# Chunk scores of a gated linear attention: query columns as stationary operand, one raw copy, four transposes, one mask

**Profile.** How to read it: one execution, slowest core, us unless ns; L and a number is a source line. 1 busy time by engine, 2 the same in 40 slices (tenths; PEclk the granted TensorE clock), 3 DMA queues, 4 the chain that set the end, 5 groups by cost and what they waited for, 6 DMA issues and landing times.

```text
span 856.9 us, 12639 instructions
## 1 busy us (share of the span) xinstructions
PE 825.3 (96%) x5143; PEld 748.4 (87%) x5143; DVE 498.2 (58%) x786; ACT 444.8 (52%) x652; POOL 239.4 (28%) x104
## 2 busy tenths in 40 slices
PE   7898999999999999999989999999999999999996
PEld 5797789999999999999987878779888988988975
DVE  6989533222222111257563654578799698788985
ACT  4657725343434443465523233356677478577663
POOL 4000025776875974969620000000000000000000
PEclk9997799999999999999999999999999999999999
DMA  9519026435535635545476003288799789879801
GB/s 368 130 50 63 8 98 252 148 127 175 200 140 177 216 99 197 190 157 208 160 244 240 1 27 120 107 319 308 256 348 338 264 296 352 300 255 356 291 1 52
DMA packets 39755, 163.62 MB, mean 191 GB/s; under 512 B 12616, under 2 KB 13912, under 8 KB 32144
## 3 DMA queue, kind: packets, MB, share of 16 engines
q1 hardware_dynamic: 31184, 152.19, 49.8%
q0 software_dynamic: 2528, 9.06, 2.9%
q10 hardware_dynamic: 5984, 1.54, 2.4%
HBM read 156.56 MB, written 6.22 MB: 190 GB/s over the span
## 4 chain that ended last, share of the span: by engine, by line
PE 62%; POOL 14%; issue 12%; DVE 9%; ACT 3%; POOLq 0%; DVEq 0%; ACTq 0%
POOL w_lo L557 14%; PE pair L1696 6%; PE pair L2117 6%; PE pair L2112 5%; PE pair L2113 5%; PE pair L1664 4%; PE pair L1666 4%; PE pair L1665 4%; PE pair L2158 3%; PE pair L2162 3%; PE pair L2159 3%; DVE m_lo L1028 2%; PE pair L2095 2%; PE pair L2178 2%; PE pair L1953 2%
## 5 line engine op out<-in xcount | busy, mean ns | idle before, releaser
L557 POOL TENSOR_TENSOR w_lo<-ring,w_hi 128x2048 fp32r<-128x2048 f32 (+1 forms) x72 | 218.7, 3063 | 113.9 <-ACT w_hi L735 113.9
L1028 DVE TENSOR_TENSOR m_lo<-ring,m_hi 128x1792 fp32r<-128x1792 f32 (+1 forms) x120 | 195.3, 1649 | 37.4 <-ACT m_hi L864 35.9
L864 ACT CAST m_hi<-ring 128x1792 fp32r<-128x1792 f32 (+1 forms) x120 | 166.2, 1396 | 75.1 <-PE pair L2117 56.0
L1664 PE MATMUL pair<-x_hi,w_hi 128*128 128x280 f32 x544 | 159.8, 294 | 1.3 <-POOL w_lo L557 1.2
L1666 PE MATMUL pair<-x_hi,w_lo 128*128 128x280 f32 x544 | 158.2, 291 | 0.0
L1665 PE MATMUL pair<-x_lo,w_hi 128*128 128x280 f32 x544 | 158.2, 291 | 0.0
L735 ACT CAST w_hi<-ring 128x2048 fp32r<-128x2048 f32 x45 | 85.8, 1907 | 63.3 <-PE pair L1666 63.3
L1664 PEld LDWEIGHTS pair<-x_hi,w_hi 128*128 128x128 f32 x544 | 102.3, 188 | 2.7 <-issue 0.9
L1665 PEld LDWEIGHTS pair<-x_lo,w_hi 128*128 128x128 f32 x544 | 102.2, 188 | 0.1
L1666 PEld LDWEIGHTS pair<-x_hi,w_lo 128*128 128x128 f32 x544 | 102.0, 187 | 0.0
L2112 PE MATMUL pair<-m_hi,xg_hi 128*128 128x448 f32 x256 | 95.2, 372 | 0.9 <-ACT xg_lo L899 0.9
(11 more groups left out here) (367 smaller groups left out, 1378.5 us busy)
## 6 DMA issues: line engine op xcount, KB each, us to landing
ring<-in_main SPq DMA_DIRECT2D x58, 1024.0 KB, 4.9
ring<-in_up SPq DMA_DIRECT2D x64, 896.0 KB, 5.2
ring<-in_down SPq DMA_DIRECT2D x56, 512.0 KB, 5.1
work<-in_sgla POOLq DMA_DIRECT2D x8, 512.0 KB, 5.3
out_glas<-work POOLq DMA_DIRECT2D x8, 512.0 KB, 3.9
xT<-in_xT SPq DMA_DIRECT2D x1, 1120.0 KB, 5.3
out_yT<-xn ACTq DMA_DIRECT2D x4, 132.0 KB, 1.8
out_yT<-xn SPq DMA_DIRECT2D x4, 132.0 KB, 1.8
```

The lines of the kernel that those rows point to most:

```text
L557: last = nc.gpsimd.tensor_tensor(w_lo[i % 3][:, t, :], ring[:, i % RAW, :].rearrange("p (t m) -> p t m", m=P)[:, t, :], w_hi[i % 3][:, t, ...
L864: nc.scalar.copy(m_hi[n % NHI][:, 0:size], ringf[:, at_:at_ + size]).then_inc(hi_ready, 1)
L1028: v.tensor_tensor(m_lo[:, at_:at_ + size], ringf[:, at_:at_ + size], m_hi[n % NHI][:, 0:size].bitcast(F32), ALU.subtract).then_inc(lo_read ...
L1664: mm(out, wh, hi, start=start, stop=False)
```

**Old kernel.**

- time, median of 3 runs: 859.04 us
- the profiled execution's own time: 858.73 us
- its span in the trace: 856.9 us
- busy in the span: TensorE matmuls (PE): 825.3 us, 96%
- weight loads (PEld): 748.4 us, 87%
- VectorE (DVE): 498.2 us, 58%
- ScalarE (ACT): 444.8 us, 52%
- GpSimd (POOL): 239.4 us, 28%
- the chain that ended last: PE, POOL, issue, DVE, ACT: 62%, 14%, 12%, 9%, 3%
- scores before (L1953), 128 records of matmuls: 452.3 to 484.7 us from the span's start

**Computes.**

```python
def step(S, inp):
    qc, kc, vc, gc = inp
    bc = jnp.cumsum(gc, axis=2)
    diff = bc[:, :, :, None, :] - bc[:, :, None, :, :]
    decay = jnp.where(causal, jnp.exp(jnp.where(causal, diff, 0.0)), 0.0)
    att = jnp.einsum('bhtk,bhsk,bhtsk->bhts', qc, kc, decay)
    o = (jnp.einsum('bhtk,bhkv->bhtv', qc * jnp.exp(bc), S)
         + jnp.einsum('bhts,bhsv->bhtv', att, vc))
    blast = bc[:, :, -1:, :]
    S = (jnp.exp(blast[:, :, 0, :, None]) * S
         + jnp.einsum('bhsk,bhsv->bhkv', kc * jnp.exp(blast - bc), vc))
    return S, o
```

**Patch.** The operands of the scores change places: the 17 columns of a query sub-block are the stationary operand and the keys of that sub-block (17 to 68 columns) the moving one, without repeats. The result of sub-block i lands on PSUM partitions 32i to 32i+16, in four column groups of the array; queries are now on the partitions and keys on the columns. ScalarE copies all 113 partitions raw to SBUF (`att_raw`), TensorE turns them by one transpose a head, and VectorE masks the whole chunk in one operation. The two copies of ScalarE share one semaphore. The turned scores lie in the PSUM half that also takes the keys' rows. Once, ahead of the first chunk, VectorE sets the PSUM region of the scores to zero, and the memset of `attS` goes.

```diff
+QR = 32 * (NSUB - 1) + SUB
...
+        def values_at(c):
+            return 2 * c + 2 if c else 1
+        def scores_at(c):
+            return 2 * c + 1 if c else 2
...
+            def raw_scores(c):
+                act.wait_ge(att_done, 2 * c + 1)
+                nc.scalar.copy(att_raw, pairs[2][0:QR, 1, 0:H * CH]).then_inc(raw_copied, 1)
...
             values_as_rows(0)
+            raw_scores(0)
...
                     nc.scalar.activation(sq_chunk(c), o_chunk(oT, c), ACT.Square).then_inc(osq_ready, 1)
+                    raw_scores(c + 1)
                     values_as_rows(c + 1)
...
-            link(v.memset(attS, 0.0))
 
             def mask_scores(c):
                 if c >= 2:
                     dve.wait_ge(o_done, c - 1)
-                dve.wait_ge(att_done, c + 1)
-                for i in range(NSUB):
-                    w = SUB * (i + 1)
-                    a = pairs[2][0:w, 1, 0:H * CH].rearrange("p (h t) -> p h t", h=H)[:, :, SUB * i:w]
-                    m = bc(cst[0:w, C_MASK + SUB * i:C_MASK + w].unsqueeze(1), [w, H, SUB])
-                    v.tensor_tensor(attS[0:w, c % 2, :, SUB * i:w], a, m, ALU.mult).then_inc(att_copied, 1)
+                dve.wait_ge(att_done, 2 * c + 2)
+                a = pairs[2][0:CH, 0, 0:H * P].rearrange("p (h n t) -> p h n t", h=H, t=32)[:, :, :, 0:SUB]
+                m = bc(cst[0:CH, C_MASK:C_MASK + CH].unsqueeze(1), [CH, H, CH])
+                v.tensor_tensor(attS[:, c % 2].rearrange("p h (n t) -> p h n t", t=SUB), a,
+                                m.rearrange("p h (n t) -> p h n t", t=SUB), ALU.mult).then_inc(att_copied, 1)
...
+            dve.wait_ge(so_copied, 1)
+            v.memset(pairs[2][0:QR, 1, 0:H * CH], 0.0).then_inc(att_copied, 1)
+            keys_as_rows(0)
             mask_scores(0)
-            keys_as_rows(0)
...
             def scores(c):
                 if c == 0:
                     pe.wait_ge(dec_ready, NSUB + 1)
+                    pe.wait_ge(att_copied, 1)
                 else:
-                    pe.wait_ge(att_copied, NSUB * c)
+                    pe.wait_ge(raw_copied, scores_at(c - 1))
                 for h in range(H):
                     for i in range(NSUB):
                         w = SUB * (i + 1)
-                        at_ = h * CH + SUB * i
-                        q = qd[:, h, c * CH + SUB * i:c * CH + w]
-                        r = min(2 * i + 2, 6)
-                        last = mm(pairs[2][0:w, 1, at_:at_ + r * SUB].rearrange("p (r t) -> p r t", r=r),
-                                  kd[i][:, h, c * w:(c + 1) * w], bc(q.unsqueeze(1), [P, r, SUB]), start=True, stop=True)
+                        first = c * CH + SUB * i
+                        last = mm(pairs[2][32 * i:32 * i + SUB, 1, h * CH:h * CH + w], qd[:, h, first:first + SUB],
+                                  kd[i][:, h, c * w:(c + 1) * w], start=True, stop=True)
+                last.then_inc(att_done, 1)
+
+            def turn_scores(c):
+                pe.wait_ge(raw_copied, scores_at(c))
+                pe.wait_ge(ktr_copied, c + 1 if c == 0 else c)
+                for h in range(H):
+                    last = nc.tensor.transpose(pairs[2][0:CH, 0, h * P:h * P + QR], att_raw[:, h * CH:(h + 1) * CH],
+                                               ident[0:QR, 0:QR])
                 last.then_inc(att_done, 1)
...
             def key_rows(c):
                 if c:
-                    pe.wait_ge(ktr_copied, c)
+                    pe.wait_ge(att_copied, c + 2)
...
             scores(0)
+            turn_scores(0)
             pe.wait_ge(q_copied, 24)
             for c in range(NCH):
                 chunk_output(c)
                 if c + 1 < NCH:
                     scores(c + 1)
                     value_rows(c + 1)
+                    turn_scores(c + 1)
                 if c + 1 < NCH:
                     state_update(c)
                     key_rows(c + 1)
```

More of the change, by code:

```diff
@@ L237, in sq_chunk @@
             return v.rearrange("p (h c t) -> p h c t", h=H, c=VC)
+        def values_at(c):
+            return 2 * c + 2 if c else 1
+        def scores_at(c):
+            return 2 * c + 1 if c else 2
+        att_raw = nc.alloc_sbuf_tensor_at("att_raw", [P, H * CH], F32,
+                                          offset=where["ring"] + 4 * (ROLL + 2 * NSQ + 2 * NSUM))[0:QR]
         def sum_chunk(ap, c):
@@ L364, in build @@
         dec_arg, dec_exp, dec_ready = sem("dec_arg"), sem("dec_exp"), sem("dec_ready")
-        vtr_done, vtr_copied, ktr_done, ktr_copied = (sem(n) for n in ("vtr_done", "vtr_copied", "ktr_done", "ktr_copied"))
+        vtr_done, raw_copied, ktr_done, ktr_copied = (sem(n) for n in ("vtr_done", "raw_copied", "ktr_done", "ktr_copied"))
         att_done, att_copied, o_done, o_copied, kv_done, S_ready = (
@@ L833, in values_as_rows @@
                     last = nc.scalar.copy(vtok[c % 2][:, u * 512:(u + 1) * 512], pairs[0][0:CH, u, :])
-                last.then_inc(vtr_copied, 1)
+                last.then_inc(raw_copied, 1)
             values_as_rows(0)
+            raw_scores(0)
             def root(out, src):
@@ L1958, in value_rows @@
                 if c:
-                    pe.wait_ge(vtr_copied, c)
+                    pe.wait_ge(raw_copied, values_at(c - 1))
                 if c >= 2:
@@ L1977, in chunk_output @@
             def chunk_output(c):
-                pe.wait_ge(att_copied, NSUB * (c + 1))
-                pe.wait_ge(vtr_copied, c + 1)
+                pe.wait_ge(att_copied, c + 2)
+                pe.wait_ge(raw_copied, values_at(c))
                 if c:
@@ L2015, in _ @@
                     pe.wait_ge(osq_ready, 2 * (c + 1))
-                    pe.wait_ge(vtr_copied, c + 2)
+                    pe.wait_ge(raw_copied, values_at(c + 1))
                     n = H * CH if c else NSUM
```

**After the run.** Change in run time: -0.93%.

The changed kernel takes 851.28 us (median of 4 runs, 849.92 to 851.76) against 859.52 us (4 runs, 858.96 to 860.90) for the kernel before in the same comparison. The ratio is 0.9907, 95% interval 0.9891 to 0.9923. The profiled executions took 858.73 and 851.66 us, with spans of 856.9 and 849.9 us; the 7.0 us between the spans is what the traces can account for, while the medians lie 8.2 us apart and single runs of the kernel before 1.9 us.

The account below looks back on a forecast made before the run. TensorE was taken to bound the changed stretch: 1.7 - 0.44 - 0.1, about 1.2 us a chunk, 3.5 us for three chunks, plus about 0.7 for the first, sum 4.2 us; predicted 854.8 us, 80% between 852.3 and 858.2.

Parts of the forecast that it names:

- 60 ns a record, 1.9 us a chunk for the new scores: New score products on TensorE: estimated from the router's 67 ns records, 1.7 us a chunk less than before.
- TensorE bounds the stretch, so what the scores lose comes off the end: Scores, 3.62 us a chunk, then values' transposes without a gap: nothing hides behind another engine, so savings count chunk by chunk.
- the four new transposes of a chunk cost about 0.44 us: Added on TensorE behind the values' transposes: four transposes a chunk, as long as the keys' four, 0.44 us.
- ScalarE's raw copy of the scores is hidden behind the values' transposes: ScalarE copies raw scores in about 0.35 us while TensorE does the values' transposes, 0.87 us, so the copy is hidden.
- the single mask lies beside the state products: After the new transposes in each chunk, the one mask runs beside the state products; 0.1 us allowed.
- 0.7 us for the first chunk: First chunk, nothing to hide behind: copy, transposes and mask some 1.8 us against 0.83 before; gain 1.7 - 1.0, about 0.7 us.
- The way to the other side, the clock: Thinner products might halve the clock: four times 2.3 us more, about 864 us; slower by over 0.2% given 0.10.

**Why the prediction was right in direction and wrong in size.**

The forecast was 854.8 us, 4.2 us of gain, with a range from 852.3 to 858.2. The measured time was 851.28 us, below the range.

**The main cause.** The gain comes from the score products themselves: at the full clock they fell from 3.53 to 0.60 us a chunk, 110 to 19 ns for each of 32 records. Taking the change apart in steps, third chunk, each read from the start of the scores to the start of the next products:

| kernel | scores, us | ns a record | step |
|---|---|---|---|
| before | 3.53 | 110 | |
| before, repeated columns left out | 2.46 | 77 | 1.07 |
| the same, products of one stationary width in a row | 1.56 | 49 | 0.90 |
| queries stationary, 17 wide, all in one column group | 1.39 | 43 | 0.17 |
| four column groups, one after the other | 1.05 | 33 | 0.34 |
| four column groups in turn (the change) | 0.60 | 19 | 0.45 |

So no single part did it: repeats 1.07 us, changes of the stationary width 0.90, column groups working side by side 0.79, and 0.17 for the rest. (From the fourth row to the fifth the order of the products changes with the group; records of one group began as far apart in either order.) Of the 2.93 us, 2.17 came off the period of a chunk: the transposes of the scores took 0.41, waiting for ScalarE's raw copy 0.33, and 0.02 lay behind them. The whole kernel's span fell by 7.0 us, 1.86 in the first chunk, 0.95 in the second, and 2.19 and 2.16 in the others, less 0.13 by which the stage began later.

**The step that failed: 60 ns a record, 1.9 us a chunk for the new scores.** It was sized from the router's products, six records in 0.40 us, which load 88 stationary columns in one place of the array. The measured figure is 19 ns, 0.60 us a chunk. Even with all products in one column group the records took 43 ns on average. There the time went with the wider of the two operands, whichever it was: starts lay 25, 33, 47 and 62 ns apart with 17, 34, 51 and 68 columns stationary and 17 moved, and 25 to 29, 30, 44 to 47 and 58 ns with the widths the other way round. So the router's 88 columns were no fair measure; and that neighbours in different column groups overlap was not priced at all. The term came out 2.93 us a chunk, not 1.7.

**Right in the main: TensorE bounds the stretch, so what the scores lose comes off the end.** The spans differ by 7.0 us, all of it inside the stage, nothing given back behind it. But ScalarE's raw copy and VectorE's mask now stand between the scores and the update of S, so not every part of the 2.93 us came through.

**Right: the four new transposes of a chunk cost about 0.44 us.** From their start to the next products it was 0.41 us.

**Wrong: ScalarE's raw copy of the scores is hidden behind the values' transposes.** With scores of 1.05 us (the same products, ordered group by group) it was hidden. With 0.60 us ScalarE is not done with the chunk before: it first copies the outputs (0.67 us) and squares them (0.66 us), which the forecast left out, and TensorE waits 0.33 us a chunk for the raw scores. Group by group the scores took 0.45 us longer, but the transposes of the scores began only 0.15 us later: of this last step of 0.45 us, 0.30 ran into ScalarE.

**Right, but with nothing to spare: the single mask lies beside the state products.** 0.1 us was allowed for it; from the state products to the update of S it was 1.08 us, before it 1.06. Before, VectorE waited 0.70 us ahead of that update; now the mask and a sum fill the time (0.44 and 0.43 us), and VectorE goes into the update without a wait.

**Too small: 0.7 us for the first chunk.** It gained 1.86 us. Copy, transposes and mask with their hand-overs, forecast as 1.8 us, took 2.0 from the end of the scores to the output; the scores were shorter.

**The way to the other side, the clock, was real and its price smaller.** The forecast named it as the strongest way to a slower kernel, with 2.3 us of loss in each of four chunks. In the profile of the changed kernel the granted clock fell once in the four chunks, to 0.50 from about 457 to 460 us, after a standstill of TensorE of 1.42 us; the second chunk gained 0.95 us where the others gained about 2.2, so the fall cost some 1.2 us, once. With seven extra products in that standstill the clock stayed at 1.00 and the kernel took 849.69 us. But that the standstill was the cause is not shown: one execution without the extra products took 849.92 us at the same mean clock, and with all scores in one column group TensorE stood still for 1.05 us and the clock stayed up. For the old order of operands the clock was decisive: without the repeats each chunk's scores lost 1.07 us at full clock, but the clock was at 0.50 for some 13 us and the kernel took 859.21 us, no less than before. With the standstill of its first chunk filled it took 859.14 us, and the clock fell with TensorE busy all the time. The repeats had not been free, as their 1.07 us show; in the one profiled execution with them the clock stayed up. What lets the clock fall stays open.

**What to carry to other kernels.**

Thin products (17 stationary columns here) should go to different column groups in turn, and products of unlike stationary width should not alternate; with the operands laid out for it, both are a matter of the order of loops and can be read from the starts of records at full clock. In these runs the time of a chunk's scores then was that of the group with the most moved columns (eight records, 61 ns apart), so even loads of the groups might save more; that wasn't tried. When such a stretch gets short, look at once at who feeds and empties it: here ScalarE's queue took over. And before columns that look useless are taken out, read the granted clock of the stages behind them, since what is saved can be lost there, and read it in several executions, since it differs from one to the next.

**What the runs showed of the hardware that was not expected.**

- FP32 records of 17 stationary and 17 to 68 moved columns began on average 43 ns apart in one column group, 33 ns with the four groups one after the other, and 19 ns with the groups in turn. In turn, the group with 68 moved columns kept its 61 ns and the others ran beside it.
- Changes of the stationary width from 17 to 34, 51 to 68 and 68 to 17 cost about 100 ns each, from 34 to 51 nothing: 2.46 against 1.56 us for the same products with 11 and 2 of the costly changes.
- Inside one column group it made no great difference which operand was the wide one: 62 ns a record with 68 stationary and 17 moved columns, 58 the other way round.
- The granted clock fell to 0.50 in a stretch in which TensorE was busy without a gap (1.00 of each microsecond from 452 to 460 us); so busy time alone does not tell that the clock stays up. In another run it stayed at 1.00 after TensorE had stood still for 1.05 us. What lets it fall stays open.
- Left open: whether a raw copy ahead of the square on ScalarE would win back the 0.33 us a chunk. It wasn't tried.
